# Query, key and value projections of a retention layer in seven-product form, convolutions between the rotations

**Profile.** The page is one execution under the profiler, slowest core; times in us unless marked ns, Lnnn a source line. Parts: engine busy times, 40 slices in busy tenths (PEclk is TensorE's granted clock), DMA queues, the critical chain, the costliest instruction groups (busy, mean ns, idle before and its releaser), DMA issues.

```text
span 2053.9 us, 39608 instructions
## 1 busy us (share of the span) xinstructions
PE 2019.4 (98%) x17030; PEld 1902.8 (93%) x17030; DVE 1140.1 (56%) x1978; ACT 375.9 (18%) x781; POOL 1037.4 (51%) x791
## 2 busy tenths in 40 slices
PE   8999999999999999999989999999999999999998
PEld 7898887899998999978788999999999999999998
DVE  3755134456515675335757577726772455576752
ACT  1343012133202000024421210001000231120000
POOL 0220000358753888400001568885888677547884
PEclk9999999999999999999999999999999999999999
DMA  8454443344443444523002344444444544434441
GB/s 313 146 163 160 145 164 114 140 166 167 165 167 127 176 168 165 190 102 116 30 5 102 112 158 170 176 167 162 168 165 166 204 165 145 153 114 167 173 175 62
DMA packets 44025, 307.66 MB, mean 150 GB/s; under 512 B 5305, under 2 KB 5561, under 8 KB 8017
## 3 DMA queue, kind: packets, MB, share of 16 engines
q1 hardware_dynamic: 40752, 291.78, 39.8%
q0 software_dynamic: 2096, 7.31, 1.3%
q10 hardware_dynamic: 1008, 6.10, 0.7%
HBM read 302.54 MB, written 2.62 MB: 149 GB/s over the span
## 4 chain that ended last, share of the span: by engine, by line
PE 92%; DVE 6%; issue 1%; ACT 1%; DMA 0%; DVEq 0%; SPq 0%; ACTq 0%
PE ps L610 58%; PE ps L252 15%; PE ps L311 5%; PE ps L249 2%; PE ps L271 1%; PE ps L286 1%; DVE sb_work L425 1%; PE ps L1705 1%; DVE sb_xn L2642 1%; DVE sb_work L418 1%; PE ps L1730 1%; PE ps L393 0%; PE ps L2357 0%; PE ps L2351 0%; DVE sb_h L811 0%
## 5 line engine op out<-in xcount | busy, mean ns | idle before, releaser
L610 PE MATMUL ps<-sb_work,sb_ring 128*128 128x128 f32 x3968 | 476.2, 275 | 0.3 <-DVE sb_work L2024 0.3
L610 PEld LDWEIGHTS ps<-sb_work,sb_ring 128*128 128x128 f32 x3968 | 459.4, 192 | 1.0 <-issue 0.5
L573 POOL TENSOR_TENSOR sb_table<-sb_ring 128x512 f32<-128x512 f32 x128 | 163.9, 1281 | 458.7 <-PE ps L610 216.2
L610 PE MATMUL ps<-sb_work,sb_table 128*128 128x128 f32 x2256 | 285.4, 275 | 0.0
L610 PEld LDWEIGHTS ps<-sb_work,sb_table 128*128 128x128 f32 x2256 | 268.4, 192 | 0.0
L576 POOL TENSOR_TENSOR sb_ring<-sb_ring 128x512 f32<-128x512 f32 x193 | 266.5, 1381 | 0.0
L575 POOL TENSOR_TENSOR sb_table<-sb_table,sb_ring 128x512 f32<-128x512 f32 x128 | 179.5, 1402 | 10.0
L610 PE MATMUL ps<-sb_xn,sb_ring 128*128 128x128 f32 x1440 | 175.5, 275 | 0.0
L578 POOL TENSOR_TENSOR sb_table<-sb_ring,sb_table 128x512 f32<-128x512 f32 x128 | 171.2, 1337 | 0.0
L610 PEld LDWEIGHTS ps<-sb_xn,sb_ring 128*128 128x128 f32 x1440 | 168.6, 192 | 0.4
L252 PE MATMUL ps<-sb_work,sb_ring 128*128 128x256 f32 x736 | 162.8, 380 | 0.0
(11 more groups left out here) (447 smaller groups left out, 2942.3 us busy)
## 6 DMA issues: line engine op xcount, KB each, us to landing
sb_ring<-stream SPq DMA_DIRECT2D x275, 1024.0 KB, 4.8
sb_table<-decay ACTq DMA_DIRECT2D x2, 768.0 KB, 21.4
bias_rows<-sb_relg POOLq DMA_DIRECT2D x1, 1536.0 KB, 35.3
sb_con<-consts ACTq DMA_DIRECT2D x1, 1216.0 KB, 10.3
sb_table<-lora POOLq DMA_DIRECT2D x1, 1152.0 KB, 6.1
sb_h<-x SPq DMA_DIRECT2D x2, 512.0 KB, 6.4
sb_ring<-stream SPq DMA_DIRECT2D x2, 512.0 KB, 8.1
sb_work<-gates ACTq DMA_DIRECT2D x1, 1024.0 KB, 14.9
```

Source lines behind the costliest of these rows:

```text
L573: v.tensor_tensor(s[:, 0], a[1][0], a[1][1], ALU.add).then_inc(S["fw_ready"], 1)
L610: ins = mm(fast_bank(c, g, b)[:, i * P:i * P + P], *(sides[::-1] if token_major else sides), start=first and i == 0 and j == 0, stop=last ...
```

**Starting point.**

| | us |
|---|---|
| median of 3 runs | 2056.08 (2054.57 to 2059.51) |
| profiled execution, its own time | 2055.71 |
| its span in the trace | 2053.9 |
| TensorE busy | 2019.4 (98%), granted clock 0.995 |
| VectorE busy | 1140.1 (56%) |
| ScalarE busy | 375.9 (18%) |
| GpSimd busy | 1037.4 (51%) |

**Reference program.**

```python
def first_block(x, norm_in_g, w_in, ...):
    h = rms_norm(x, norm_in_g)
    q, k, v, g_ret, x_lru, g_lru = split(h @ w_in, IN_SPLITS)    # 1024 columns each
    q, k = rotary(q), rotary(k)          # [x1 cos - x2 sin, x1 sin + x2 cos]
    o = chunkwise_retention(q, k, v)
    c = causal_depthwise_conv(x_lru, conv_w, conv_b)
    r = rg_lru(c, gate_a_w, gate_a_b, gate_x_w, gate_x_b, lru_lambda)
    ...
```

**Patch.** All eight query and key units take the seven-product form, as the value units do, so twelve units are prepared by GpSimd, which starts as soon as the first is loaded and no longer waits for the eight convolutions. The sums of the input are built right after the normalized input. A query or key unit is added up into the head's own buffer, ScalarE makes the crosswise copies from there, and the rotation is in place in SBUF. Four convolutions stay ahead of the rotations, four follow every second rotation. The exponential of the recurrence's parameter runs earlier on ScalarE.

```diff
-    stages = [("b1_xlru", 4, 0), ("b1_q", 4, 0), ("b1_k", 4, 0), ("b1_v", 0, 4), ("b1_gret", 4, 0),
+    stages = [("b1_xlru", 4, 0), ("b1_q", 0, 4), ("b1_k", 0, 4), ("b1_v", 0, 4), ("b1_gret", 4, 0),
...
-        if name == "b1_v":
-            start, units, outs = PLAN[name][0], 4, 4
+        if name == "b1_fast":
+            start, units, outs = PLAN["b1_q"][0] + 0, 12, 12
...
# ScalarE
     for u in range(8):
-        c.wait_done(act, n0 + u)
+        copy_first(c, act, u)
+        act.wait_ge(S["fast_read"], u + 1)
+        head = W[u // 4][:, 2 * (u % 4):2 * (u % 4) + 2, :].rearrange("p a b -> p (a b)")
         if u >= 2:
             act.wait_ge(S["b1_rotated"], u - 1)
-        nc.scalar.activation(c.hid[0:64, u % 2, :], c.bank(q0 + u)[64:128, :], ACT.Copy, scale=-1.0)\
+        nc.scalar.activation(c.hid[0:64, u % 2, :], head[64:128, :], ACT.Copy, scale=-1.0)\
             .then_inc(S["b1_half_turn"], 1)
...
# TensorE
-    for u in range(8):
-        p_unit(c, pe, n0 + u, q0 + u, c.xn)
+    for u in range(0, 12):
+        z = u - 0
+        pe.wait_ge(S["fw_ready"], 4 * z + 4)
+        if z < 2:
...
+        else:
+            pe.wait_ge(S["fast_read"], z - 1)
+        fast_products(c, pe, n0 + u, z, range(4), lambda k, j, t: c.xn[:, 2 * k + j, t * P:t * P + P],
+                      lambda k, m: xt[:, m, k, :], z, True, True,
+                      (lambda: pe.wait_ge(S["b1_spread"], 4)) if z == 0 else None, u >= 8)\
+            .then_inc(S[f"unit_done{(n0 + u) % UNITS}"], 1)
         if u >= 5:
             lru_gates(u - 5)
...
# VectorE
+    dve.wait_ge(S["xn_ready"], 8)
+    spread_input(c, dve, c.xn, W[3], S["b1_spread"], 0)
...
-    def rotate(u):
...
-        dve.wait_ge(S["b1_half_turn"], 2 * u + 2)
-        c.read(v.tensor_tensor(dst, c.bank(q0 + u), c.c("cos"), ALU.mult), q0 + u)
-        ch.step(v.tensor_tensor(c.t1[:, u % 2, :], c.hid[:, u % 2, :], c.c("sin"), ALU.mult))
-        c.wait_read(dve, q0 + u)
-        v.tensor_tensor(dst, dst, c.t1[:, u % 2, :], ALU.add).then_inc(S["b1_rotated"], 1)
+    def summed(u):
...
+        fast_sum(c, dve, u - 0, head, lambda: c.wait_done(dve, PLAN["b1_q"][0] + u), ch)
+
+    def turned(u):
...
+        dve.wait_ge(S["fast_read"], u - 0 + 1)
+        dve.wait_ge(S["b1_half_turn"], 2 * u + 2)
+        v.tensor_tensor(c.t1[:, u % 2, :], c.hid[:, u % 2, :], c.c("sin"), ALU.mult)
+        ch.step(v.tensor_tensor(head, head, c.c("cos"), ALU.mult))
+        v.tensor_tensor(head, head, c.t1[:, u % 2, :], ALU.add).then_inc(S["b1_rotated"], 1)
...
-    for b in range(8):
+    for b in range(4):
         conv(b)
...
-    for u in range(8):
-        rotate(u)
-        if u == 2:
-            spread_input(c, dve, c.xn, W[3], S["b1_spread"], 0)
-        if u >= 5:
-            decay(u - 5)
+    for u in range(0, 8):
+        summed(u)
+        if u >= 6:
+            decay(u - 6)
+        turned(u)
+        if u % 2:
+            conv(4 + u // 2)
     for u in range(4):
         if u > 1:
             dve.wait_ge(S["b1_v_kept"], u - 1)
-        fast_sum(c, dve, 0 + u, c.t1[:, u % 2, :], lambda: c.wait_done(dve, PLAN["b1_v"][0] + u), ch)
-        decay(u + 3)
+        fast_sum(c, dve, 8 + u, c.t1[:, u % 2, :], lambda: c.wait_done(dve, PLAN["b1_v"][0] + u), ch)
+        decay(u + 2)
+    decay(6)
     decay(7)
...
# GpSimd
-            pool.wait_ge(S["b1_conv"], 8)
-            prepare_weights(c, pool, "b1_v")
+            prepare_weights(c, pool, "b1_fast")
```

More of the change, by code:

```diff
@@ L493 @@
 FAST = ["b2_ffn", "l0_ffn1", "l0_ffn2", "l1_ffn1", "l1_ffn2"]
-FAST_ORDER = ["b1_v", "b2_ffn", "l0_ffn1", "l0_x", "l0_ffn2", "l1_ffn1", "gm", "l1_x", "l1_ffn2"]
+FAST_ORDER = ["b1_fast", "b2_ffn", "l0_ffn1", "l0_x", "l0_ffn2", "l1_ffn1", "gm", "l1_x", "l1_ffn2"]
 PREPS = 3
@@ L581, in fast_base @@
 def fast_base(g):
-    return 2 * (g % 2) + (0 if g < FAST_G["b2_ffn"] else 4)
+    if g < FAST_G["b2_ffn"]:
+        return 2 * (g % 2)
+    return 4 + 2 * (g % 2)
 def fast_bank(c, g, b):
@@ L843, in b1_scalar @@
     rms_root(c, act, NK["b1_in"])
+    act.wait_ge(S["b1_pad"], 2)
+    nc.scalar.activation(c.small[:, 8:16], c.small[:, 0:8], ACT.Exp, scale=-1.0).then_inc(S["b1_exp"], 1)
     n0, q0 = PLAN["b1_xlru"]
-    act.wait_ge(S["b1_pad"], 1)
     for u in range(2, 4):
@@ L849, in b1_scalar @@
                                     c.bank(q0 + u).rearrange("p (m t) -> p m t", m=2), ACT.Copy), q0 + u)
-    act.wait_ge(S["b1_pad"], 2)
-    nc.scalar.activation(c.small[:, 8:16], c.small[:, 0:8], ACT.Exp, scale=-1.0).then_inc(S["b1_exp"], 1)
     def lru_gates(n):
@@ L871, in b1_scalar @@
     for u in range(8):
-        c.wait_done(act, n0 + u)
+        copy_first(c, act, u)
+        act.wait_ge(S["fast_read"], u + 1)
+        head = W[u // 4][:, 2 * (u % 4):2 * (u % 4) + 2, :].rearrange("p a b -> p (a b)")
         if u >= 2:
             act.wait_ge(S["b1_rotated"], u - 1)
-        nc.scalar.activation(c.hid[0:64, u % 2, :], c.bank(q0 + u)[64:128, :], ACT.Copy, scale=-1.0)\
+        nc.scalar.activation(c.hid[0:64, u % 2, :], head[64:128, :], ACT.Copy, scale=-1.0)\
             .then_inc(S["b1_half_turn"], 1)
-        nc.scalar.activation(c.hid[64:128, u % 2, :], c.bank(q0 + u)[0:64, :], ACT.Copy)\
+        nc.scalar.activation(c.hid[64:128, u % 2, :], head[0:64, :], ACT.Copy)\
             .then_inc(S["b1_half_turn"], 1)
@@ L882, in b1_scalar @@
     for u in range(4):
-        copy_first(c, act, 0 + u)
-        act.wait_ge(S["fast_read"], 0 + u + 1)
+        copy_first(c, act, 8 + u)
+        act.wait_ge(S["fast_read"], 8 + u + 1)
         nc.scalar.activation(v[:, :, u * 256:u * 256 + 256].rearrange("p t (i n) -> p i t n", i=2),
@@ L946, in lru_gates @@
         mm.then_inc(S["b1_gate_mm"], 1)
-    for u in range(8):
-        p_unit(c, pe, n0 + u, q0 + u, c.xn)
+    xt = W[3][:, :, :].rearrange("p a b -> p (a b)").rearrange("p (s k t) -> p s k t", s=4, k=4)
+    for u in range(0, 12):
+        z = u - 0
+        pe.wait_ge(S["fw_ready"], 4 * z + 4)
+        if z < 2:
+            for q in (PLAN["b1_xlru"][1] + 2 * z, PLAN["b1_xlru"][1] + 2 * z + 1):
+                c.wait_read(pe, q)
+        else:
[4 more added lines that the diff above has]
+            .then_inc(S[f"unit_done{(n0 + u) % UNITS}"], 1)
         if u >= 5:
             lru_gates(u - 5)
[L952 to L965, removed]
     lru_gates(7)
@@ L1012, in b1_tensor @@
     scores(0)
-    pe.wait_ge(S["fast_read"], 3)
+    pe.wait_ge(S["fast_read"], 11)
     gate_unit(0)
     gate_unit(1)
-    pe.wait_ge(S["fast_read"], 4)
+    pe.wait_ge(S["fast_read"], 12)
     outputs(0)
@@ L1089, in conv @@
         ins.then_inc(S["b1_conv"], 1)
-    def rotate(u):
-        _, q0 = PLAN["b1_q"]
-        dst = W[u // 4][:, 2 * (u % 4):2 * (u % 4) + 2, :].rearrange("p a b -> p (a b)")
+    def summed(u):
+        head = W[u // 4][:, 2 * (u % 4):2 * (u % 4) + 2, :].rearrange("p a b -> p (a b)")
+        fast_sum(c, dve, u - 0, head, lambda: c.wait_done(dve, PLAN["b1_q"][0] + u), ch)
+    def turned(u):
+        head = W[u // 4][:, 2 * (u % 4):2 * (u % 4) + 2, :].rearrange("p a b -> p (a b)")
+        dve.wait_ge(S["fast_read"], u - 0 + 1)
         dve.wait_ge(S["b1_half_turn"], 2 * u + 2)
-        c.read(v.tensor_tensor(dst, c.bank(q0 + u), c.c("cos"), ALU.mult), q0 + u)
-        ch.step(v.tensor_tensor(c.t1[:, u % 2, :], c.hid[:, u % 2, :], c.c("sin"), ALU.mult))
-        c.wait_read(dve, q0 + u)
-        v.tensor_tensor(dst, dst, c.t1[:, u % 2, :], ALU.add).then_inc(S["b1_rotated"], 1)
+        v.tensor_tensor(c.t1[:, u % 2, :], c.hid[:, u % 2, :], c.c("sin"), ALU.mult)
+        ch.step(v.tensor_tensor(head, head, c.c("cos"), ALU.mult))
+        v.tensor_tensor(head, head, c.t1[:, u % 2, :], ALU.add).then_inc(S["b1_rotated"], 1)
     def decay(n):
```

**Outcome.** The kernel now needs 0.63% more time.

| | before | after |
|---|---|---|
| median, us | 2056.6 (2054.57 to 2059.51, 4 runs) | 2069.78 (2068.91 to 2072.21, 4 runs) |
| ratio | | 1.0063, 95% interval 1.0051 to 1.0075 |
| span of the profiled execution | 2053.9 | 2067.1 |
| from the first query unit to the first scores, us | 127.51 - 40.23 = 87.28 | 141.71 - 37.86 = 103.85 |
| TensorE idle in that stretch | 0 | 103.85 - 90.08 = 13.77 |

The kernel became 13.2 us slower. The stretch in which the change acts grew by 16.6 us; in the profiled execution after, TensorE reached it 2.4 us earlier (it had waited 6.9 us in place of 8.4 for the first weights of the launch, and the products on them took 0.8 us less), and what follows the stretch was 1.0 us shorter, which leaves the 13.2 us of the two spans.

What follows compares the result with a forecast made beforehand. TensorE was taken to set the time where the change acts. From 2056.1 us before, minus 5.0 saved on TensorE, plus 2.5 of TensorE waits, the forecast was 2053.6 us, range 2049.5 to 2061.

Steps and rivals of the forecast that it cites:

- The saving on TensorE: Eight query and key units on TensorE, each 0.63 us shorter in seven-product form: 5.0 us less, alone giving 2051.1 us.
- GpSimd's preparation: Four GpSimd additions per unit, in two tiles: 5.1 us alone, 6.9 beside VectorE, over TensorE's 6.25 us per unit.
- VectorE's time for a unit: VectorE's sums, rotation and half a convolution per query or key unit: 4.6 us uncontended, 8.9 contended, taken as about 7.3.
- The collision itself: VectorE's rotation addition slows beside GpSimd's additions: 0.69 us alone, 1.65 us beside GpSimd.
- The lead: TensorE's lead of two bank pairs over VectorE's sums was to absorb most of the delay of the first units.
- The 2.5 us for TensorE's waits: All waiting of TensorE that the change adds, charged as 2.5 us in the forecast sum.
- The other way: Both engines contended throughout, VectorE about 9 us per unit: 17 us less some 8 of lead, near 2065 us; slower, chance 0.14.

**Why the prediction was wrong.**

The forecast was 2053.6 us, 2.5 us less than before; the kernel took 2069.8 us, 13.2 us more. The main cause: GpSimd's additions for eight more units run beside VectorE (60.2 us of them in the stretch from the first query unit to the first scores, 24.0 before), and a VectorE instruction on SBUF that meets one waits until it ends. So the sums of the products come late, and TensorE waits for them. With GpSimd's additions cut to 4 columns, and every other engine's work in the stretch unchanged, TensorE never waited there and the kernel took 2051.3 us.

- **The saving on TensorE: right.** Eight units at 0.63 us less each were reckoned as 5.0 us, ending at 2051.1 us. With the additions cut to 4 columns the stretch was 5.2 us shorter than before, and the kernel took 2051.3 us.
- **GpSimd's preparation, feared to exceed a TensorE unit: tight, but not what TensorE waited for.** With the convolutions cut to one of four taps and GpSimd's additions whole, units followed each other at 6.25 to 6.56 us until a sum was late, the longest behind 0.3 us of waiting for GpSimd, and the kernel took 2056.6 us.
- **VectorE's time for a unit, the first step that failed: 7.3 us taken, 8.6 measured.** The 7.3 us lay between 4.6 (alone) and 8.9 (always beside GpSimd); a wait for ScalarE's two copies was named beside them without a number. From the first sum at 54.28 us to that of the first value unit at 123.11, it is 68.83 / 8 = 8.6 us a unit, against 6.25 on TensorE. The collision itself was named, its durations were right (0.69 us alone, 1.64 to 1.76 beside GpSimd), and its share was not put too low: the work that was reckoned with (sums, rotation, half a convolution) took about 6.4 us a unit, since GpSimd was idle for a third of that time. What was missing is 1.3 us a unit of idle time, most of it waits for ScalarE's copies, and 0.9 us of the recurrence's decay instructions, which fall in the same units. That VectorE's busy time, with the decay in it, came to 7.3 us a unit as well is luck.
- **The lead, the second step that failed: gone before it began.** TensorE may fill two pairs of PSUM banks, so it can be two units ahead of the sums, and that was to absorb most of the delay. But GpSimd no longer waits for the convolutions and starts at 30 us, in the middle of VectorE's chain of tiny parameter instructions for the recurrence and ahead of its convolutions. Those instructions were in no term of the sum. The tiny ones went from 0.17 to 1.2 us where they met an addition, and three taps of a convolution from 1.5 to as much as 4.3 us, so the sum of the first unit began 10 us after its products were done.
- **What each of the two is worth, an estimate from these rows:** the eleventh unit began 87.05 us after the first, behind the sum of the ninth; without waits, with the additions cut, it was 66.95 us. With the first sum at 44.2 us and 7.3 us a unit, the ninth sum would have ended at 104.3 us, and TensorE would have come to the eleventh unit at 104.8, with nothing to wait for. The late start and the longer unit put that sum off by some 10 us each.
- **The 2.5 us for TensorE's waits: 13.7 us in three waits,** and behind them 7.3 us at a granted clock of 0.50, in no term of the sum either. Filling the waits with other products kept the clock at 1.00 behind the first, but the next wait, 4.8 us, stood two units on, VectorE took 68.3 us for its eight units in place of 68.8, and the kernel took 2073.3 us: VectorE sets the pace, and the slow clock mostly fills time that TensorE would else have waited.
- **The other way, VectorE at about 9 us a unit and 2065 us:** its direction and its engine were right, and its chance of 0.14 was too low. That its time was near is in part luck: it supposed contended durations throughout, which did not come, and left out the waits for ScalarE, the late start and the clock.

The Trainium skill states, on the page "SBUF — State Buffer", section "Who interferes with whom", that VectorE and GpSimd share a pair of SBUF ports as an exclusive lock, and that a VectorE instruction with two SBUF inputs contends with a GpSimd instruction that reads SBUF. For VectorE's two-port modes the section says that whoever issues first has the pair for the whole instruction and the other "fully blocks". It also says that a VectorE instruction with at most one SBUF input, outside those modes, does not contend. The trace agrees, and shows the wait for a whole instruction with two SBUF inputs too: a VectorE instruction on 8 columns with both inputs in SBUF took 1.2 us beside GpSimd's additions of 1.27, 0.65 beside halves of 0.7, and sums that read one input from PSUM kept 0.40 to 0.43 us.

What GpSimd's work adds thus goes by the number of VectorE's instructions on SBUF and not by their size: about 1.0 us to one on 8 columns (0.17 to 1.2) and to one on 512 (0.69 to between 1.64 and 1.76).

What stays open: how much of the 13.2 us the new order of the convolutions adds by itself, as it was not tried alone, and what the kernel would have taken with GpSimd held back until VectorE's first convolutions are done, which no run tried either.

**What to carry to other kernels.**

Before work is given to GpSimd beside a busy VectorE, count VectorE's instructions on SBUF that fall beside it, and add to each that meets one nearly the length of a GpSimd instruction (1.0 us for additions of 1.27 here), tiny ones and those ahead of the stretch included. Put a number on VectorE's waits for other engines as well. If the sum per unit exceeds TensorE's unit, the lead of the buffers shrinks with every unit, and a late start can use it up before the first. Sums with one input in PSUM kept their time here, so moving an operand from PSUM to SBUF has a price that its time alone does not show (0.68 us from PSUM, 0.69 alone and 1.22 on average from SBUF). Where the engine that was waited for sets the pace, as VectorE did here, a higher clock behind the wait gives little back.

**What the runs showed of the hardware.**

- A VectorE instruction on 8 columns took nearly as long beside GpSimd as GpSimd's addition on 512 (1.2 us beside 1.27), and the two engines took turns, instruction by instruction; with halved additions, of 0.70 us, it took 0.65.
- GpSimd pays too: an addition went from 1.27 us to 1.72 beside 512-column instructions of VectorE, and two halves from 1.41 to 1.91. An addition on 4 columns took 0.20 us.
- TensorE's granted clock fell within a wait of 5.4 us (0.85 on average over it) and stood at 0.50 for the next 5.2 us of work; behind the wait that was filled but for 1.83 us it stayed at 1.00.
